# Joining the filter stage and the long-convolution stage of an eight-core diffusion-backbone kernel in one block

## The chip, the cores and the metric

The kernel runs on one Trainium2 chip, on all 8 cores. Six cores share the 1024 latent tokens (172 output tokens each), two share the 256 context tokens. Every core runs the same program on its own tokens, and no core waits for another. The metric is the device time of the slowest core, in microseconds (us).

## The reference

One layer: norm and modulation, an input projection, differential attention, a gated long convolution (Hyena), gates, an output projection and an MLP. The change touches the long convolution and the work that makes its filters:

```python
def _hyena_filters(L, w1, b1, w2, b2, w3, freq):
    ...                                   # a small sine network gives h, times a decay
    two_sided = jnp.concatenate([fwd[:1] + bwd[:1], fwd[1:],
                                 jnp.zeros((1, HYENA_ORDER, D_HYENA), jnp.float32),
                                 bwd[1:][::-1]], axis=0)
    return jnp.fft.rfft(two_sided, axis=0)

def _fftconv(u, hf, bias):
    U = jnp.fft.rfft(uf, n=2 * L, axis=1)
    y = jnp.fft.irfft(U * hf[None], n=2 * L, axis=1)[:, :L]
    return (y + uf * bias.astype(jnp.float32)).astype(u.dtype)

def _hyena(u, ...):
    v, x1, x2 = jnp.split(_short_conv(u, conv_w, conv_b), 3, axis=-1)
    hf = _hyena_filters(L, w1, b1, w2, b2, w3, freq)
    z = x1 * _fftconv(v, hf[:, 0], hy_bias[0])
    return x2 * _fftconv(z, hf[:, 1], hy_bias[1])
```

## The kernel before

The kernel is a row of stages, each a block in which every engine has its own queue of instructions, and which ends when all engines are done. The order is written out by hand. The last three stages are the filters (`fi`), the long convolution (`hy`) and the tail (`tl`: projections and MLP).

All transforms are matmuls with sine and cosine tables. For precision each operand is split into an upper and a lower part (`hi`, `lo`), and one product is three matmuls (`products`, L102 to L104). The upper part is made by ScalarE (ACT) as a copy that rounds, the lower one by VectorE (DVE) or GpSimd (POOL) as a difference.

**Filters.** There are two halves, one for each order of the filter. The first half's operand was made in the stage before. The second half's operand is made here during the first half: matmuls (`fi_tap`), DVE (`pair`, which counts `made` to 4) and then 17 splits, 8 for odd and 9 for even frequencies: `upper` on ACT (L1797) and `lower` on POOL (L1745). Each half has 9 units, which make 17 runs of 6 matmuls, each run into one PSUM bank. I number the runs 0 to 33; the second half is 17 to 33. All units but the fifth of a half have an odd and an even run. ACT scales the odd run into a slot of `ob` (`scale`, L1804), DVE adds and subtracts the even run (`cross`, L1868 and L1871), and SyncE (SP) stores both to the DRAM tensor `s_spec` (L1731). There are `NB` banks for this, 3 before, so run x waits until run x - 3 was read. There are `OB` = 5 slots, so `scale` or `cross` of run x waits until the store of run x - 5 has landed.

**Long convolution.** z (2 MB) is loaded from DRAM in the filters' second half, in 8 parts. Its two halves are added and subtracted (`fold`, L2094 and L2095) and split (`split_fold` on ACT, L2055 and L2056; `fold_low` on DVE, L2099 and L2100), for 4 tiles. Then comes a forward transform of 16 table runs of 12 matmuls each, 3 for each tile; after two runs DVE multiplies by a spectrum loaded from `s_spec`. Then 16 inverse runs, the product with `x1`, four more folds, 16 forward runs, and a last transform to the core's own tokens with the table `owntab` (2.75 MB). A table (512 KB) is loaded by POOL into 4 slots, as soon as the run four before has ended. The attention's head norms run beside it: the squares (ACT, L2066), their sums over partitions (PE, L2002), a square root, and four reciprocals on DVE (L2159), each behind the folds of a tile.

Between the two stages stand the filters' last stores, the block's end, four table loads, two spectrum loads and `x1` (2 MB, L1949).

## Time and profile before

| | |
|---|---|
| median of 3 runs | 1057.3 us (1054.91 to 1133.88) |
| profiled execution | 1059.16 us |
| its slowest core, first to last instruction | 1057.4 us (cores 1039.5 to 1057.4) |
| busy: PE / DVE / ACT / POOL | 87% / 63% / 34% / 10% |
| HBM read / written | 160.07 MB / 21.00 MB |

The profile is of core 0, the slowest. PE is the engine of matmuls. The run's time is 1.8 us more than the span. The granted TensorE clock is given as a share of 2.4 GHz. The stretch of the change is from 561 to 836 us of the span.

### The profile page before, as it was taken

The page shows a single profiled execution, that of the slowest core. Times are in us where ns is not written, and L with a number is a line of the kernel's source. Part 1 is how long each engine was busy: PE and PEld are TensorE (multiplying, and loading weights), DVE is VectorE, ACT ScalarE, POOL GpSimd, SP SyncE. Part 2 cuts the span into 40 slices and gives each one's busy share as a digit, 9 for nine tenths or more (in the row PEclk, how much of TensorE's full clock was granted, in tenths as well). Part 3 has the DMA queues.
Part 4 walks back from the last instruction along what each step waited for, and adds up shares of the span by engine and source line. Part 5 has one row for each costly group of instructions (what it writes and reads, how often), then busy time and mean ns, then how long its engine had stood idle before and what let it go on. Part 6 is the DMA issues. An engine that isn't in the chain of part 4 may idle for free. (4 is left out here: it accounts for less than half of the span.)

```text
span 1057.4 us, 13914 instructions; the slowest of 8 cores (1039.5 to 1057.4 us)
## 1 busy us (share of the span) xinstructions
PE 917.0 (87%) x5302; PEld 805.6 (76%) x5302; DVE 663.9 (63%) x1040; ACT 363.2 (34%) x600; POOL 101.0 (10%) x140
## 2 busy tenths in 40 slices
PE   3485999759999999998985794999798988799996
PEld 1464888648899889897874573888687987799996
DVE  5996556742775657653567745665666147899652
ACT  5543233221433424332341243120111226576540
POOL 0000001010000000001001440332132000000000
PEclk9877888879999999999997786889888988799998
DMA  8925797451343423329535177786477678477730
GB/s 247 332 74 150 202 287 244 129 195 51 110 110 82 113 81 95 91 70 320 159 106 170 69 242 262 231 251 199 137 225 259 229 225 310 127 243 244 265 105 27
DMA packets 59498, 186.86 MB, mean 177 GB/s; under 512 B 8487, under 2 KB 14345, under 8 KB 58922
## 3 DMA queue, kind: packets, MB, share of 16 engines
q1 hardware_dynamic: 45930, 135.70, 40.9%
q0 software_dynamic: 13504, 50.29, 14.9%
q8 instruction: 43, 0.70, 0.3%
q14 instruction: 21, 0.17, 0.0%
HBM read 160.07 MB, written 21.00 MB: 171 GB/s over the span
## 5 line engine op out<-in xcount | busy, mean ns | idle before, releaser
L2377 DVE TENSOR_TENSOR tl_wlo<-hy_raw,tl_whi 128x1024 fp32r<-128x1024 f32 x72 | 86.6, 1220 | 5.5 <-ACT tl_whi L2324 5.5
L2324 ACT ACTIVATE tl_whi<-hy_raw 128x1024 fp32r<-128x1024 f32 x72 | 75.4, 1053 | 25.4 <-PE tl_b L113 16.5
L1440 DVE TENSOR_REDUCE at_nmax<-at_s 86x1 f32<-86x1280 f32 x32 | 46.1, 1481 | 55.3 <-PE at_s L1182 54.1
L102 PE MATMUL own_u<-sequence_hhi,sequence_whi 128*128 128x512 f32 x128 | 55.9, 436 | 23.5 <-DVE ip_folded L795 14.0
L157 DVE TENSOR_TENSOR sequence_wlo<-sequence_raw,sequence_whi 128x1024 fp32r<-128x1024 f32 x36 | 43.6, 1219 | 41.6 <-ACT sequence_whi L152 41.5
L1352 ACT ACTIVATE at_e<-at_s,at_nmax 86x1280 f32<-86x1280 f32 x32 | 42.3, 1324 | 78.2 <-DVE at_nmax L1440 42.1
L102 PE MATMUL at_proj<-sequence_whi,sequence_hhi 128*128 128x256 f32 x224 | 65.5, 292 | 0.0
L152 ACT ACTIVATE sequence_whi<-sequence_raw 128x1024 fp32r<-128x1024 f32 x36 | 37.8, 1061 | 77.4 <-DMA sequence_raw<-in_w_inputs 59.1
L104 PE MATMUL at_proj<-sequence_whi,sequence_hlo 128*128 128x256 f32 x224 | 63.3, 282 | 0.0
L103 PE MATMUL at_proj<-sequence_wlo,sequence_hhi 128*128 128x256 f32 x224 | 63.3, 282 | 0.0
L111 PE MATMUL tl_b<-tl_hop,tl_whi 128*128 128x344 f32 x256 | 47.9, 330 | 7.8 <-DVE tl_hop L2436 7.8
L103 PE MATMUL own_u<-sequence_hlo,sequence_whi 128*128 128x512 f32 x128 | 54.6, 427 | 0.0
L104 PE MATMUL own_u<-sequence_hhi,sequence_wlo 128*128 128x512 f32 x128 | 54.6, 427 | 0.0
L102 PEld LDWEIGHTS own_u<-sequence_hhi,sequence_whi 128*128 128x128 f32 x128 | 27.2, 213 | 30.8 <-issue 23.1
L111 PEld LDWEIGHTS tl_b<-tl_hop,tl_whi 128*128 128x128 f32 x256 | 41.3, 195 | 8.2 <-issue 8.2
L111 PE MATMUL tl_b<-tl_uop,tl_whi 128*128 128x344 f32 x256 | 46.9, 325 | 0.0
L1259 PE MATMUL at_proj<-at_own,at_gw 128*128 128x172 f32 x256 | 43.1, 323 | 3.3 <-DMA at_gw<-in_w_gates 3.1
L1259 PEld LDWEIGHTS at_proj<-at_own,at_gw 128*128 128x128 f32 x256 | 39.1, 196 | 8.2 <-issue 7.0
L102 PEld LDWEIGHTS at_proj<-sequence_whi,sequence_hhi 128*128 128x128 f32 x224 | 42.8, 191 | 2.8 <-issue 2.8
L2063 ACT ACTIVATE hy_gchi<-hy_scr 128x512 fp32r<-128x512 f32 x16 | 10.1, 632 | 98.3 <-DVE hy_scr L2135 98.3
L103 PEld LDWEIGHTS at_proj<-sequence_wlo,sequence_hhi 128*128 128x128 f32 x224 | 42.8, 191 | 0.0
L102 PE MATMUL at_proj<-sequence_hhi,sequence_whi 128*128 128x512 f32 x104 | 42.8, 412 | 0.0
(327 smaller groups left out, 2435.2 us busy)
## 6 DMA issues: line engine op xcount, KB each, us to landing
hy_raw<-in_w_tail SPq DMA_DIRECT2D x84, 512.0 KB, 4.9
hy_tab<-in_hy_tab POOLq DMA_DIRECT2D x48, 512.0 KB, 4.7
sequence_raw<-in_w_inputs SPq DMA_DIRECT2D x20, 512.0 KB, 8.8
ip_wa<-in_w_adaT SPq DMA_DIRECT2D x19, 512.0 KB, 9.2
sequence_raw<-in_w_kv SPq DMA_DIRECT2D x16, 512.0 KB, 4.2
at_gw<-in_w_gates SPq DMA_DIRECT2D x16, 512.0 KB, 5.3
s_spec<-fi_ob SPq DMA_DIRECT2D x28, 256.0 KB, 2.3
hy_spec<-s_spec SPq DMA_DIRECT2D x14, 512.0 KB, 5.3
```

The costliest lines, as they stand in the source:

```text
L102: pe.matmul(out, w_hi, x_hi, start=first, stop=False)
L103: pe.matmul(out, w_hi, x_lo, start=False, stop=False)
L104: return pe.matmul(out, w_lo, x_hi, start=False, stop=last)
L111: pe.matmul(out[:, 0:2], w, x[k], start=first and k == 0, stop=False)
L152: act.activation(g.w_hi[:, j % SLOTS], g.ring.place(j)[:], ACT.Copy).then_inc(g.hi_done, 1)
L157: dve.tensor_tensor(g.w_lo[:, j % SLOTS], g.ring.place(j)[:], g.w_hi[:, j % SLOTS], ALU.subtract).then_inc(g.lo_done, 1)
L1259: mm = pe.matmul(proj[0][:, 0:OW], gw[n % GW][:, k], own[:, k], start=k == 0, stop=k == KD - 1)
L1352: act.activation(out[0:QT], scores[m][0:QT, 0:KEYS], ACT.Exp, bias=nmax[0:QT, m:m + 1], accum_out=total[0:QT, u % 2:u % 2 + 1]).then_inc(e ...
L1440: dve.tensor_reduce(nmax[0:QT, m:m + 1], scores[m][0:QT, 0:KEYS], AX.X, ALU.max, negate=True).then_inc(maxed[m], 1)
L2063: act.activation(gc_hi[:, n % FT], scr[n % 2][:, 0], ACT.Copy).then_inc(g_hi, 1)
L2324: act.activation(w_hi[j % SLOTS][:], raw[j % RAW][:], ACT.Copy).then_inc(hi_done, 1)
L2377: dve.tensor_tensor(w_lo[j % SLOTS][:], raw[j % RAW][:], w_hi[j % SLOTS][:], ALU.subtract).then_inc(lo_done, 1)
```

## The change

Both stages now stand in one block: each engine goes from its filter queue to its long-convolution queue by itself, and what the block's end had ordered is now said by waits (`all_stored`, `banks_read`, `filters_made`). In detail:

- z, four table slots, the two spectrum slots and the first four folds have places that are free in the filters' second half (`HyenaStart`). SP loads z in two parts of 1 MB ahead of the store of run 13 (`Z_AT`), and the first two spectra ahead of the store of run 25. POOL loads the first four tables behind its lower parts.
- The first four folds are made in the second half: behind the unit's `cross` on DVE, with `split_fold` behind the unit's `scale` on ACT, from the fourth unit on (`FOLD_FROM` = 3). They have places of their own, so `fold` no longer waits for the fold two before.
- The 9 even lower parts go from POOL to DVE. `scale` of run 8 goes ahead of ACT's last two odd upper parts. `NB` is 4.
- The norm's sums go behind three pairs of forward runs, the root behind the sixth product, and each reciprocal ahead of its tile's wait for PE.
- `owntab` is loaded in 4 parts (688 KB) during the last inverse and forward runs, `x2` ahead of the third spectrum of the second forward. `x1` is loaded once the last filter matmul and the last store are done.

```diff
@@ filters
-    NB = 3
+    NB = 4
+    Z_AT = R - 4
...
             for x in range(2 * R):
-                if R + 2 <= x < R + 2 + 2 * HT:
+                if x == Z_AT:
                     sp.wait_ge(made, PAIRS)
-                    sp.dma_start(g.z_sb[:, x - R - 2], g.z[0, :, x - R - 2]).then_inc(g.z_in, 16)
+                    for half in range(2):
+                        at = slice(half * HT, (half + 1) * HT)
+                        sp.dma_start(hy.z[:, at], g.z[0, :, at]).then_inc(hy.z_in, 16)
+                elif x == R + 8:
+                    for y in range(R - OB, R):
+                        sp.wait_ge(*stored_by(y))
...
+                    for n in range(2):
+                        hy.load_spec(sp, g, n)
...
-            for i in range(len(SPLITS)):
+            for i in range(ODDS):
                 lower(i)
-            pool.wait_ge(split_lo, len(SPLITS))
+            pool.wait_ge(made, PAIRS)
+            for m in range(HY_SLOTS):
+                hy.load_table(pool, g, m, m)
...
             for u in range(M):
                 scale_unit(M + u)
+                if u >= FOLD_FROM and u - FOLD_FROM < HT:
+                    hy.split_fold(act, u - FOLD_FROM)
...
+            for i in range(ODDS, len(SPLITS)):
+                if i == ODDS + 4:
+                    cross(M)
+                lower_even(i)
+            for u in range(1, M):
+                if UN[u][1] != 2:
+                    cross(M + u)
+                if u == FOLD_FROM:
+                    dve.wait_ge(hy.z_in, 32)
+                if u >= FOLD_FROM and u - FOLD_FROM < HT:
+                    hy.fold(dve, u - FOLD_FROM)
+                    if u > FOLD_FROM:
+                        hy.fold_low(dve, u - FOLD_FROM - 1)
+            hy.fold_low(dve, HT - 1)
@@ long convolution
+            g.filters_made(sp)
             sp.dma_start(x1[:], g.z[1]).then_inc(x1_in, 16)
...
+                if run == FWD_U + 4:
+                    load_own(0)
+                elif run in OWN_PARTS:
+                    if run == OWN_PARTS[0]:
+                        pool.wait_ge(folded, 2 * HT)
+                    load_own(1 + OWN_PARTS.index(run))
...
+                    if n == 3:
+                        squares()
...
+                    dve.reciprocal(sq[:, heads], sq[:, heads]).then_inc(a_inv, 1)
                     dve.wait_ge(runs, FWD_U + 4 * i + 4)
...
-                    heads = slice(i * AQ, (i + 1) * AQ)
-                    dve.reciprocal(sq[:, heads], sq[:, heads]).then_inc(a_inv, 1)
```

SP's queue in the filters, from the end of the first half on. `s_spec<-fi_ob` is a store, `all_z<-s_z` a load of z. Before:

```order
L1731 DMA s_spec<-fi_ob 128x512 x6
L1727 DMA all_z<-s_z 128x512
L1731 DMA s_spec<-fi_ob 128x512
L1727 DMA all_z<-s_z 128x512
L1731 DMA s_spec<-fi_ob 128x512
L1727 DMA all_z<-s_z 128x512
```

Now, from the second store of run 12 (`all_hyspec` is a spectrum slot):

```order
L1804 DMA s_spec<-fi_ob 15x512
L1793 DMA all_z<-s_z 128x2048 x2
L1804 DMA s_spec<-fi_ob 128x512 x12
L1646 DMA all_hyspec_5319<-s_spec 128x1536
L1646 DMA all_hyspec_5320<-s_spec 128x1024
L1804 DMA s_spec<-fi_ob 1x512 x2
```

The loads of z moved from between the stores of runs 19 to 26 to a place ahead of the stores of runs 13 to 24, all at once.

ACT's queue in the filters (`fi_ob` is a `scale`, `sequence_xhi` an upper part). Before:

```order
L1804 ACTIVATE fi_ob<-fi_b,fi_wf 128x512 x4
L1797 ACTIVATE sequence_xhi<-fi_eo 128x512 x8
L1804 ACTIVATE fi_ob<-fi_b,fi_wf 128x512 x5
L1797 ACTIVATE sequence_xhi<-fi_eo 128x512 x9
L1804 ACTIVATE fi_ob<-fi_b,fi_wf 128x512 x9
```

Now, from the same place on (`all_ehi`, `all_ohi` are the upper parts of a fold):

```order
L1870 ACTIVATE sequence_xhi<-fi_eo 128x512 x6
L1877 ACTIVATE fi_ob<-fi_b,fi_wf 128x512
L1870 ACTIVATE sequence_xhi<-fi_eo 128x512 x2
L1877 ACTIVATE fi_ob<-fi_b,fi_wf 128x512 x4
L1870 ACTIVATE sequence_xhi<-fi_eo 128x512 x9
L1877 ACTIVATE fi_ob<-fi_b,fi_wf 128x512 x4
L1659 ACTIVATE all_ehi<-all_e 128x512
L1660 ACTIVATE all_ohi<-all_o 128x512
L1877 ACTIVATE fi_ob<-fi_b,fi_wf 128x512
L1659 ACTIVATE all_ehi<-all_e 128x512
L1660 ACTIVATE all_ohi<-all_o 128x512
L1877 ACTIVATE fi_ob<-fi_b,fi_wf 128x512
```

Each of the four pairs of upper parts stands between two `scale`s; the last pair stands ahead of the `scale` of run 30.

## Rows read from the trace of the kernel before

**Rows 1.** Stretches: length, busy PE, PEld, DVE, ACT, POOL; granted clock, DMA share, GB/s.

```profile
638.20:657.50 19.30, 4.98 (x9) 2.53 (x8) 13.18 (x22) 8.58 (x11) 2.17 (x4) 0.56 0.77 247
...
670.00:690.00 20.00, 20.00 (x78) 16.61 (x77) 13.14 (x21) 3.46 (x6) 7.18 (x9) 0.81 0.83 256
...
710.00:730.00 20.00, 19.87 (x84) 16.05 (x84) 10.11 (x14) 2.36 (x5) 5.96 (x9) 0.94 0.76 239
```

**Rows 2.** PE's matmuls around the stage's end: start, duration, idle before.

```profile
637.84 0.39 PE L104 MATMUL fi_b<-sequence_xhi,fi_tab 128*128 128x512 f32 x1
644.64 4.96 PE L2002 MATMUL hy_b<-hy_sq,all_ones 128*128 128x344 f32 x8 [6.42 <-ACT hy_sq L2066]
657.52 0.80 PE L102 MATMUL hy_b<-hy_ehi,hy_tab 128*128 128x512 f32 x1 [7.92 <-DMA hy_tab<-in_hy_tab]
...
661.31 0.39 PE L102 MATMUL hy_b<-hy_ehi,hy_tab 128*128 128x512 f32 x1
661.54 0.39 PE L103 MATMUL hy_b<-hy_elo,hy_tab 128*128 128x512 f32 x1
```

**Rows 3.** PE, ACT and POOL in the filters; merged rows: start, first to last, count.

```profile
600.23 0.76 PE L102 MATMUL fi_b<-sequence_xhi,fi_tab 128*128 128x512 f32 x1 [6.89 <-ACT fi_ob L1804]
...
599.41 1.25 ACT L1804 ACTIVATE fi_ob<-fi_b,fi_wf 128x512 f32<-128x512 f32 x2
...
611.65 4.80 ACT L1797 ACTIVATE sequence_xhi<-fi_eo 128x512 fp32r<-128x512 f32 x9 [0.73 <-PE fi_b L104]
...
599.06 2.50 POOL L1745 TENSOR_TENSOR sequence_xlo<-fi_eo,sequence_xhi 128x512 fp32r<-128x512 f32 x2 [2.55 <-ACT sequence_xhi L1797]
```

**Rows 4.** DVE: four plain operations in a row, and the `cross` of run 24.

```profile
568.21 2.48 DVE L1842 TENSOR_TENSOR fi_t<-fi_tap,sequence_decay 128x512 f32<-128x512 f32 x4
...
624.62 0.75 DVE L1868 SCALAR_TENSOR_TENSOR fi_ob<-fi_b,fi_wf,fi_ob 128x512 f32<-128x512 f32 x1 [1.32 <-PE fi_b L104]
625.29 0.74 DVE L1871 SCALAR_TENSOR_TENSOR fi_ob<-fi_b,fi_wf,fi_ob 128x512 f32<-128x512 f32 x1
```

**Rows 5.** Transfers issued in 626 to 634 us: count, KB each, us to landing.

```profile
DMA packets 1674, 3.02 MB, mean 377 GB/s; under 512 B 201, under 2 KB 201, under 8 KB 1674
...
s_spec<-fi_ob SPq DMA_DIRECT2D x4, 256.0 KB, 2.6
```

**Rows 6.** Transfers issued in 798 to 820 us.

```profile
hy_owntab<-in_own_tab POOLq DMA_DIRECT2D x1, 2752.0 KB, 12.6
hy_tab<-in_hy_tab POOLq DMA_DIRECT2D x1, 512.0 KB, 4.8
hy_spec<-s_spec SPq DMA_DIRECT2D x1, 512.0 KB, 12.3
hy_x<-s_x SPq DMA_DIRECT2D x1, 344.0 KB, 12.5
```

**Rows 7.** Transfers issued in 640 to 665 us.

```profile
hy_tab<-in_hy_tab POOLq DMA_DIRECT2D x5, 512.0 KB, 16.4
hy_x<-s_z SPq DMA_DIRECT2D x1, 2048.0 KB, 15.7
```

**Rows 8.** PE behind the second folds, and DVE's reciprocal there.

```profile
760.57 0.80 PE L102 MATMUL hy_b<-hy_ehi,hy_tab 128*128 128x512 f32 x1 [3.88 <-DVE hy_olo L2100]
...
763.92 0.80 PE L102 MATMUL hy_b<-hy_ehi,hy_tab 128*128 128x512 f32 x1 [1.71 <-DVE hy_olo L2100]
...
766.65 0.48 PE L102 MATMUL hy_b<-hy_ohi,hy_tab 128*128 128x512 f32 x1
...
760.43 2.30 DVE L2159 RECIPROCAL hy_sq<-hy_sq 128x344 f32<-128x344 f32 x1
```

**Rows 9.** PE at the start of the last transform.

```profile
814.63 0.66 PE L111 MATMUL hy_b<-hy_owntab,hy_gchi 128*128 128x344 f32 x1 [2.65 <-DMA hy_owntab<-in_own_tab]
...
818.15 0.35 PE L111 MATMUL hy_b<-hy_owntab,hy_gshi 128*128 128x344 f32 x1
...
818.42 0.35 PE L111 MATMUL hy_b<-hy_owntab,hy_gchi 128*128 128x344 f32 x1
```

More of the change, by code:

```diff
@@ L1638, in stage_filters @@
         f_hi, f_lo, w3_hi, w3_lo, decay = fs.f_hi, fs.f_lo, fs.w3_hi, fs.w3_lo, fs.decay
[L1639 removed]
+        assert st.place() == fs.at and fs.at <= hy.z_at
         st.sb("came", [P, fs.size // 4])
@@ L1731, in _ @@
                     sp.dma_start(dst, src).then_inc(stored[x % OB], 16)
-            for x in range(2 * R - OB, 2 * R):
-                sp.wait_ge(*stored_by(x))
-            sp.wait_ge(nothing, 32)
+            all_stored(sp)
         @block.gpsimd
@@ L1817, in _ @@
                 upper(i)
-            for u in range(ODD_UNITS, M):
+                if i == ODDS - 3:
+                    scale_unit(ODD_UNITS)
+            for u in range(ODD_UNITS + 1, M):
                 scale_unit(u)
@@ new lines, in stage_hyena @@
+        sq_at = base + branches_end + 3 * FT * tile_
+        sq = st.over("sq", sq_at, [P, HEADS, OW])
+        own_at = sq_at + 4 * HEADS * OW
+        own_tab = st.over("owntab", own_at, [P, OWN_K, 2, OW], F32R)
+        assert own_at + 4 * 2 * OW * OWN_EARLY <= hy.z_at and own_at + 4 * 2 * OW * OWN_K <= hy.tab_at
+        at = base + 102400
+        gs_lo = st.over("gslo", at, [P, FT, CH], F32R)
+        scr = [st.over(f"scr{s}", at + (FT + 4 * s) * tile_, [P, 4, CH]) for s in range(2)]
+        x1_at = at + (FT + 8) * tile_
@@ L1928, in stage_hyena @@
-        tab_in = [st.sem(f"tab_in{s}") for s in range(SLOTS)]
-        spec_in = [st.sem(f"spec_in{s}") for s in range(2)]
-        block = st.block()
-        def spectra(j):
-            return SPEC if j == 0 else 2
+        (runs, fwd_read, g_ready, g_hi, gc_low, gs_low, p_copied, q_read, zdone, own_mm, half_out, oh_sum, oh_done,
+         a_sq, a_sum, a_var, a_std, a_inv, a_scaled) = st.sems(
+            "runs fwd_read g_ready g_hi gc_low gs_low p_copied q_read zdone own_mm half_out oh_sum oh_done "
+            "a_sq a_sum a_var a_std a_inv a_scaled")
@@ L1997, in table, with squares @@
                 return (tab[m % SLOTS][:, h] for h in range(2))
-            pe.wait_ge(a_sq, 1)
-            for a in range(HEADS // AQ):
-                pe.matmul(bank[4 + a][:, 0:AQ * OW], g.ones[:], sq[:, a * AQ:(a + 1) * AQ], start=True, stop=True
-                          ).then_inc(a_sum, 1)
+            def squares():
+                g.banks_read(pe)
+                pe.wait_ge(a_sq, 1)
+                for a in range(HEADS // AQ):
+                    pe.matmul(bank[4 + a][:, 0:AQ * OW], g.ones[:], sq[:, a * AQ:(a + 1) * AQ], start=True, stop=True
+                              ).then_inc(a_sum, 1)
             for o in range(2):
@@ L2137, in _ @@
                         product_low(n - 1)
+                    if n == 4:
+                        for a in range(HEADS // AQ):
+                            dve.wait_ge(a_sum, a + 1)
+                            dve.tensor_scalar(sq[:, a * AQ:(a + 1) * AQ], bank[4 + a][:, 0:AQ * OW], 1.0 / VD, EPS,
+                                              ALU.mult, ALU.add).then_inc(a_var, 1)
                 product_low(o * FT + FT - 1)
@@ L2512, in build @@
             stage_attention(nc, g, h_hi, h_lo, fs)
-        g.z_at = fs.raw_at + 4 * (K_BR * OW + (4 * HT + 8 + 2 + 2 * HT) * CH)
-        g.z_sb, g.z_in = st.over("z", g.z_at, [P, 2 * HT, CH]), st.sem("z_in")
-        stage_filters(nc, g, fs)
-        branches_at = st.place()
-        branches = st.sb("branches", [P, K_BR, OW])
+        assert st.place() == fs.raw_at
+        hy = HyenaStart(st, fs.raw_at)
         with stage(nc, "weights") as ws:
             raw, raw_in = [], [ws.sem(f"raw_in{s}") for s in range(TAIL_RAW)]
-            stage_hyena(nc, g, branches, raw, raw_in)
+            with stage(nc, "spectra") as both:
+                block = both.block()
+                stage_filters(nc, g, block, fs, hy)
+                branches_at = st.place()
+                branches = st.sb("branches", [P, K_BR, OW])
+                stage_hyena(nc, g, block, hy, branches, raw, raw_in)
             stage_tail(nc, g, branches, branches_at, raw, raw_in)
```

192 lines of the change are left out of this document (102 added, 90 removed).

## The prediction

> **What bounds the kernel now.** I read the busy time by stretch first, then PE's waits and its matmuls in order of time, then DVE and ACT beside them, then the landings of the transfers. PE sets the pace: in the forward transforms it is busy for all 20.00 us of a stretch [rows 1]. So a change pays only where PE stands still or where its clock is low. The largest such place is the stage's end: from 638.2 to 657.5 us PE does nothing but the norm's sums, 4.96 us [rows 1, 2]. It waits 6.42 us for the block's end and the squares, and 7.92 us for the first table, and then starts at 1.2 GHz: the nine matmuls up to 661.31 stand 0.42 us apart [rows 2]. In the running stage the spacing is 20/78 = 0.256 us at a granted clock of 0.81, and 20/84 = 0.238 us at 0.94 [rows 1]. Smaller places are 6.89 us in the filters' first half [rows 3], 3.88 and 1.71 us behind the second folds [rows 8] and 2.65 us before the last transform [rows 9].
>
> **1. First half of the filters.** PE stopped at 600.23 - 6.89 = 593.3, since run 11 needs the bank of run 8, whose `scale` stood behind ACT's uppers [rows 3]. Now run 8 is scaled earlier and there are four banks, so runs 11 and 12 go on, until about 596.1. Run 13 needs the `scale` of run 9. That is still behind the last two uppers, which wait for DVE's fourth pair, so it comes at 599.41 as before. PE waits 4.0 instead of 6.9 us and has 24 instead of 36 matmuls left. From 600.2 that is 14 matmuls at 0.42 and 10 at 0.24, to about 608.5; before the half ended at about 611.6, where ACT's nine uppers start [rows 3]. Gain 3.1 us, if nothing else is late.
>
> **2. What z's new place costs.** SP now issues z (2.1 MB) ahead of the stores of runs 13 onward, and POOL issues 2.1 MB of tables when its odd lower parts end, 599.06 + 2.50 = 601.6 [rows 3]. With the stores of runs 9 to 12 (1.0 MB) and run 13's own 0.26 MB, 5.5 MB are to be moved before that store lands, if a queue is served in order. That it is, and that a small transfer beside a large one does not slip through, rows 6 say: 512 KB needed 12.3 us beside the 2752 KB of `owntab`, and the 344 KB behind it 12.5. They give 4.0 MB (with 0.3 MB left of a table) in 12.6 us, 320 GB/s; the best stretch gives 377 [rows 5]. So 14.6 to 17.2 us, plus about 1 us of landing: 617 to 620. I take 618.5. The `cross` of run 18 needs that slot, and run 22 needs the bank of run 18. It starts at 618.5 + 1.4 = 620.0, where PE would have come at 608.5 + 5 runs of 1.54 = 616.2. So PE waits 3.8 us and restarts at 1.2 GHz, as it did after 3.88 us [rows 8]: runs 22 to 24 take 14 x 0.42 + 4 x 0.256 = 6.9 us and end at 626.9. Before, run 24 ended at 624.6, where DVE's `cross` starts [rows 4]. **The gain of step 1 is lost and 2.3 us more.** Ends: without any delay run 24 would end at 621.8 (gain 2.8; the nine lower parts, now on DVE ahead of run 20's `cross`, take about 1 us); with the store at 620 it is a loss of 3.7.
>
> The Trainium skill ("DMA: Bandwidth & Descriptors", Queues, rings and completion order) says that the DMA engines take turns between queues packet by packet and consume one queue's descriptors in the order of its ring. By that rule the stores wait for z but not for all the tables, and rows 6 agree as to the order in the queue, not as to the turns. It changes no term here.
>
> **3. The folds in the second half.** In a unit DVE does `cross` (2 x 0.67 us [rows 4]) and then `fold` (2 x 0.60, the spacing of rows 4's first row); ACT does `split_fold` (2 x 0.53) behind that, and only then the next unit's `scale` (0.56) [rows 3], for which the next `cross` waits. With 0.1 us for each hand-over that is a ring of 1.3 + 1.2 + 1.2 + 0.7 = 4.5 us per unit, where PE needs 12 x 0.256 = 3.1. From the `cross` of run 24 on: 7.3 us to the end of run 27's, 4.5 each to run 29's and run 31's, then 1.3 for run 33's and 1.3 for the last lower parts, 18.9 us, and 0.2 for the start. PE reaches the table's tile 3 after 63 matmuls, 16.1 us. So **a new wait of about 3 us stands where the gap was**, at tile 3 of the first forward run, which goes at 626.9 + 19.1 = 646.0. Before it went at 661.31 [rows 2]. That is 15.3 us. The filters' last stores, the branch to the next queue and the spectra are covered by that wait and by the two runs behind it.
>
> **4. Clock and sums.** PE's clock fell after idle times of 2.65 [rows 9] and 3.88 us, so I expect it to fall here too. It stayed at 1.2 GHz for 3.5 [rows 9] to 6.1 us [rows 8]; against 0.238 us per matmul that costs 1.5 to 2.6 us, or nothing if the clock holds. I take 2.4. The norm's sums now stand between matmuls. Their 4.96 us were at a clock of 0.56 [rows 1]; at the higher clock about half, 2.5 us (upper end 5.0). DVE's part of the norm (1.8 us) and ACT's root lie beside forward runs in which both have room: DVE 13.14 and ACT 3.46 of 20 us [rows 1]. From steps 2 to 4: 15.3 - 2.4 - 2.5 = **10.4 us**.
>
> **5. Second folds.** The reciprocal (2.30 us [rows 8]) no longer stands between the lower parts of tiles 2 and 3, so the wait of 1.71 us goes; that of 3.88 us stays, being `fold` and lower parts of tile 2. The four reciprocals now lie in time in which DVE waits for inverse runs. Since the idle time turns into time at 1.2 GHz, in which four matmuls pass, I count 1.2 us (0.9 to 2.0).
>
> **6. Last transform.** `owntab` in parts arrives before it is needed, so 2.65 us of wait go, and with them the low clock behind it: seven steps at (818.15 - 814.63)/7 = 0.50 instead of 0.27 us, 1.6 us [rows 9]. **4.2 us**, at least 2.7. The late spectrum (12.3 us [rows 6]) also comes earlier; PE does not reach its product before that.
>
> **Sum.** 10.4 + 1.2 + 4.2 = 15.8 us from 1059.16 us, 1043.4 us. The profiled run was 1.9 us above the median of the runs, 1057.3, so I predict 1042 us. The tail starts from the last transform as before and moves as a whole. With each term's ends alone the time is between 1033 and 1047.
>
> **Rivals.**
> *The queue lets the stores through.* Then step 2 gives +2.8 instead of -2.3, and if the clock also holds in step 3, 2.4 more: 1034 to 1037. For it: 256 KB stores landed in 2.6 us while the share of the engines was full [rows 5], but there with never more than two loads of 256 KB ahead. Chance 0.17.
> *Tables come late.* `x1` (2 MB in long rows) used to lie in the gap. Beside it a table took a median of 16.4 us to land, where alone 4.8 [rows 6, 7]; a slot allows three runs, 9.2 us. Now `x1` goes out behind the last store, about 649, beside tables 5 to 7. One table 4 us late and the low clock after that is 6 us, and a part of `owntab` ahead of a table may take 2 more: 1050. Against it: only `x1` itself, 6 to 7 us of transfer, competes with two tables, not with four tables and two spectra. Chance 0.18.
> *The clock takes it back.* 710 to 730 ran at 0.94, 84 matmuls for 78 [rows 1]. If with less idle time ahead the whole inverse (47 us) is granted 0.81, that is 47/20 x 1.4 = 3.3 us: 1045. The Trainium skill ("TensorE: Matmul & The Clock Gate", What's actually happening) states that dense matmuls on several cores of a die take it to 13/16 of the clock while the load lasts. The 0.81 of the forward stretch agrees, the 0.94 of as dense an inverse does not. Chance 0.10.
> *Slower.* The same starving, but lasting: if each table beside `x1` and beside the four parts of `owntab` lands as in rows 7, PE waits 16.4 - 9.2 = 7 us behind `x1` and 2 to 3 us for each part, each with a restart at 1.2 GHz: some 19 us, 1061. It decides from 16 us of such waits in all. Against it: forward stretches move 256 GB/s where 320 to 377 were reached [rows 1, 5], so a part of 0.7 MB is caught up in some 8 us. Chance 0.04.
> *Forecast.* 0.51, within 1038 to 1047.
>
> **Range and chances.** 2% is about what a measurement of this kernel can tell from no change: 21 us, that is 1036. Only the first rival crosses it: 0.18 faster, 0.79 within, 0.03 slower (the last rival and what I have not thought of). For 8 in 10 the range must take in the first rival's nearer times and the late tables: 1034 to 1052.
>
> **What the profile after would show.** PE: a wait of about 4 us before run 13 and one of 3 to 5 us before run 22, ended by a store's landing or a `cross`; stores behind z landing in 10 us or more; about 3 us before the first forward run's tile 3, ended by DVE's lower parts; no wait for the first table. Eight sums of some 0.3 us each between forward runs. No 1.71 us wait behind the second folds, and no wait for `owntab`. I am wrong if run 22 goes without a wait, if the ring of step 3 does not form, or if PE waits for tables after `x1`.

## The result, and the profile after

| | |
|---|---|
| median of 5 runs, before | 1057.3 us (1054.59 to 1133.88) |
| median of 5 runs, after | 1043.99 us (1040.23 to 1048.61) |
| ratio | 0.9886, 95% interval 0.9841 to 0.9931 |
| profiled execution after | 1043.93 us, slowest core 1 with 1042.2 us |

Some executions are disturbed and take some per cent longer; the ratios and readings leave them out, while the medians as printed take in all. The time lies 2 us above the forecast of 1042, inside the range. Step 2 was mis-sized, though, waits for tables came that the sum had put at nothing, and part of the 13 us belongs to the chip and the execution and not to the change, as a second pair of profiles shows below.

All readings of time are taken from a core's first filter matmul (561.29 us on core 0 before, 562.91 us on core 1 after), because the cores reach it at different times. "Tile 3" is the tenth matmul of the first forward run, which step 3 counts to; "the stretch" ends with the tail's first matmul.

The stretches on core 1 after, to be laid beside [rows 1]: the hole at 638.2 is largely filled with matmuls now (55 for 9).

```profile
638.20:657.50 19.30, 15.64 (x55) 12.12 (x55) 12.24 (x20) 5.27 (x8) 1.06 (x2) 0.78 0.58 185
670.00:690.00 20.00, 20.00 (x76) 15.90 (x75) 12.04 (x20) 2.30 (x4) 6.60 (x8) 0.84 0.72 214
710.00:730.00 20.00, 19.90 (x87) 15.94 (x86) 11.05 (x13) 2.74 (x5) 5.57 (x9) 1.00 0.83 243
```

PE's waits from the first half to behind the first table runs, after. The first row answers to [rows 3], the last but one to [rows 2].

```profile
601.66 0.76 PE L102 MATMUL fi_b<-sequence_xhi,fi_tab 128*128 128x512 f32 x1 [4.65 <-ACT fi_ob L1877]
616.10 0.47 PE L102 MATMUL fi_b<-sequence_xhi,at_tab 128*128 128x512 f32 x1 [3.33 <-ACT fi_ob L1877]
618.49 0.79 PE L102 MATMUL fi_b<-sequence_xhi,at_tab 128*128 128x512 f32 x1 [0.73 <-DVE fi_ob L1948]
624.79 0.51 PE L102 MATMUL fi_b<-sequence_xhi,fi_tab 128*128 128x512 f32 x1 [0.55 <-DVE fi_ob L1948]
629.11 0.50 PE L102 MATMUL fi_b<-sequence_xhi,fi_tab 128*128 128x512 f32 x1 [1.32 <-DVE fi_ob L1948]
...
642.72 0.52 PE L102 MATMUL fi_b<-sequence_xhi,fi_tab 128*128 128x512 f32 x1 [1.05 <-ACT fi_ob L1877]
651.10 0.55 PE L102 MATMUL hy_b<-all_ehi,all_hytab 128*128 128x512 f32 x1 [2.61 <-DVE all_olo L1666]
...
667.51 0.55 PE L102 MATMUL hy_b<-all_ohi,all_hytab 128*128 128x512 f32 x1 [2.40 <-DMA all_hytab<-in_hy_tab]
```

The wait of 4.65 us is that of step 1 (4.0 forecast), that of 2.61 us at tile 3 is that of step 3 (about 3). Instead of one wait of 3.8 us before run 22 there are six from 616 to 643 (one, of 0.32 us, not shown), and they begin three runs earlier, before run 19. On cores 0, 2, 4 and 5 a wait of 3.4 to 4.4 us does stand before run 22, as forecast, but beside 2.1 to 3.1 us before run 19. Behind the waits before runs 19, 20 and 22 stand a `scale` on ACT (run 15) and two `cross`es on DVE (runs 16 and 18) that wait for stores; the `cross` of run 24, the fourth row, waits for one as well:

```profile
615.27 0.69 ACT L1877 ACTIVATE fi_ob<-fi_b,fi_wf 128x512 f32<-128x512 f32 x1 [9.99 <-DMA s_spec<-fi_ob]
...
617.02 0.75 DVE L1945 SCALAR_TENSOR_TENSOR fi_ob<-fi_b,fi_wf,fi_ob 128x512 f32<-128x512 f32 x1 [6.50 <-DMA s_spec<-fi_ob]
...
623.32 0.75 DVE L1945 SCALAR_TENSOR_TENSOR fi_ob<-fi_b,fi_wf,fi_ob 128x512 f32<-128x512 f32 x1 [2.48 <-DMA s_spec<-fi_ob]
...
632.12 0.75 DVE L1945 SCALAR_TENSOR_TENSOR fi_ob<-fi_b,fi_wf,fi_ob 128x512 f32<-128x512 f32 x1 [1.75 <-DMA s_spec<-fi_ob]
...
638.20 0.75 DVE L1945 SCALAR_TENSOR_TENSOR fi_ob<-fi_b,fi_wf,fi_ob 128x512 f32<-128x512 f32 x1 [0.95 <-issue]
...
642.66 0.75 DVE L1945 SCALAR_TENSOR_TENSOR fi_ob<-fi_b,fi_wf,fi_ob 128x512 f32<-128x512 f32 x1 [0.65 <-issue]
...
647.12 0.75 DVE L1945 SCALAR_TENSOR_TENSOR fi_ob<-fi_b,fi_wf,fi_ob 128x512 f32<-128x512 f32 x1 [0.65 <-issue]
```

The transfers issued from 600 to 620 us after, in the columns of [rows 5]:

```profile
DMA packets 1704, 5.59 MB, mean 280 GB/s; under 512 B 222, under 2 KB 222, under 8 KB 1460
...
all_hytab<-in_hy_tab POOLq DMA_DIRECT2D x4, 512.0 KB, 9.7
all_z<-s_z SPq DMA_DIRECT2D x2, 1024.0 KB, 12.9
...
s_spec<-fi_ob SPq DMA_DIRECT2D x3, 224.0 KB, 8.8
s_spec<-fi_ob SPq DMA_DIRECT2D x3, 30.0 KB, 10.6
```

A store that took 2.6 us takes 8.8 to 10.6 (the landings that the trace gives are those of run 12's store). The ACT row is the `scale` of run 15: its slot is that of run 10, whose store was issued *ahead* of z. So the stores are late already beside the tables, and not only behind z. The packets of 608 to 612 us on this core show what happens there; q0 is POOL's queue with the tables, q1 is SP's (packets, MB, share of the 16 engines' time):

```profile
q0 software_dynamic: 260, 0.95, 70.4%
q1 hardware_dynamic: 263, 0.48, 36.0%
```

The two queues get the same number of packets (260 and 263), but a packet of a table is twice as large, so the tables get 0.95 MB and the stores 0.48. From 604 to 614 us POOL's queue moves 2.07 MB and SP's 1.13 MB, which is not yet all of the 1.3 MB of stores ahead of z. The last of these stores land at 615.2 and 617.5.

The last three rows of DVE's fence are the ring of step 3: 642.66 - 638.20 = 647.12 - 642.66 = 4.46 us (4.5 forecast), and from the `cross` of run 24 (632.12) to tile 3 (651.10) 18.98 us pass (18.9 and 0.2 forecast). Behind tile 3 most matmuls stand 0.43 us apart, in the low level of the clock, until 654.76, 3.7 us long.

The norm's sums, the second folds and the start of the last transform, after, to be laid beside [rows 2], [rows 8] and [rows 9]:

```profile
672.04 3.05 PE L2099 MATMUL hy_b<-hy_sq,all_ones 128*128 128x344 f32 x8
674.60 0.75 PE L102 MATMUL hy_b<-all_ehi,all_hytab 128*128 128x512 f32 x1
...
755.28 0.80 PE L102 MATMUL hy_b<-all_ehi,all_hytab 128*128 128x512 f32 x1 [3.87 <-DVE all_olo L1666]
...
803.43 0.39 PE L104 MATMUL hy_b<-all_ehi,all_hytab 128*128 128x512 f32 x1
803.66 0.32 PE L111 MATMUL hy_b<-hy_owntab,hy_gchi 128*128 128x344 f32 x1
```

From the first sum to the next matmul are 674.60 - 672.04 = 2.56 us. They are one block, not eight between runs. The wait of 3.87 us behind the second folds stays, that of 1.71 us is gone, and the last transform starts without a wait.

Where the two slowest cores differ (core 0 before, core 1 after, us):

| piece | before | after | difference | forecast |
|---|---|---|---|---|
| to the `cross` of run 24 | 63.3 | 69.2 | +5.9 | +2.3 |
| to tile 3 | 100.0 | 88.2 | -11.8 in all | -15.3 in all |
| tile 3 to the first inverse matmul | 47.4 | 54.2 | +6.8 | +4.9 |
| inverse, to the end of the second folds' wait | 51.8 | 50.0 | -1.8 | 0 |
| to the start of the last transform | 54.1 | 48.4 | -5.7 | -3.8 |
| last transform | 19.0 | 17.3 | -1.7 | -1.6 |
| stretch | 274.6 | 260.4 | -14.2 | -15.8 |

Between the last transform and the tail's first matmul lie 2.3 us more, the same before and after.

Of the spans' 15.2 us the other 1.0 lies outside: +1.6 ahead of the stretch, -2.6 in the tail.

### The profile page after: what moved, and what is told of

Its sections match the earlier page's. It is cut to its first block and busy times, and to the rows that moved or that the text cites. A ratio compares the mean times of both kernels' runs of the same rounds, so it can differ in the third digit from the quotient of the medians.

```text
span 1042.2 us, 13893 instructions; the slowest of 8 cores (1010.8 to 1042.2 us)
## 1 busy us (share of the span) xinstructions
PE 913.9 (88%) x5302; PEld 802.2 (77%) x5302; DVE 668.8 (64%) x1049; ACT 362.1 (35%) x600; POOL 91.7 (9%) x134
## 5 line engine op out<-in xcount | busy, mean ns | idle before, releaser
L104 PE MATMUL at_proj<-sequence_whi,sequence_hlo 128*128 128x256 f32 x224 | 63.3, 282 | 0.0
L103 PE MATMUL at_proj<-sequence_wlo,sequence_hhi 128*128 128x256 f32 x224 | 63.3, 282 | 0.0
L111 PE MATMUL tl_b<-tl_hop,tl_whi 128*128 128x344 f32 x256 | 47.6, 329 | 7.8 <-DVE tl_hop L2513 7.8
```

Source lines behind the costliest of these rows:

```text
L103: pe.matmul(out, w_hi, x_lo, start=False, stop=False)
L104: return pe.matmul(out, w_lo, x_hi, start=False, stop=last)
L111: pe.matmul(out[:, 0:2], w, x[k], start=first and k == 0, stop=False)
```

## The experiments

Nine altered kernels ran, and beside them the changed kernel twice and the kernel before once more, unaltered; they ran on three chips, A, B and C ("this call" in an expectation means the runs on its chip). Besides the ratio to the kernel before I give the marks of each profile as medians of its eight cores, us from the first filter matmul. In all twelve profiles the granted clock in the inverse was 1.00 on every core, so the marks can be laid side by side, but only within 2 to 3 us: after_again, after_third, x1_parts and own_late do the same up to tile 3, and reach it at 86.1 to 88.9. The ratios can be compared only within a chip.

| kernel (chip) | filters' end | tile 3 | last transform, start | stretch |
|---|---|---|---|---|
| before / after, first pair | 75.9 / 83.1 | 97.2 / 88.3 | 248.3 / 239.5 | 270.2 / 259.3 |
| z_parts (A) | 81.6 | 87.0 | 230.2 | 249.8 |
| tab_late (A) | 79.4 | 85.7 | 228.6 | 248.2 |
| z_tab (A) | 75.6 | 82.6 | 226.3 | 245.9 |
| ring_open (A) | 80.8 | 86.3 | 230.0 | 249.7 |
| after_again (B) | 82.6 | 88.0 | 231.7 | 251.3 |
| x1_parts (B) | 80.8 | 86.1 | 229.3 | 248.9 |
| own_late (B) | 81.6 | 86.9 | 235.3 | 256.3 |
| best (B) | 75.6 | 80.2 | 223.7 | 243.4 |
| before_again (C) | 75.3 | 97.3 | 240.6 | 262.0 |
| after_third (C) | 83.0 | 88.9 | 232.9 | 252.6 |
| fold_late (C) | 79.9 | 92.6 | 234.1 | 253.7 |
| nb3 (C) | 85.0 | 87.7 | 231.6 | 251.2 |

### What starves the stores: z_parts, tab_late, z_tab

z_parts loads z in 8 parts of 256 KB, one ahead of each store of runs 13 to 20:

```diff
-                if x == Z_AT:
+                if Z_AT <= x < Z_AT + 2 * HT:
                     sp.wait_ge(made, PAIRS)
-                    for half in range(2):
-                        at = slice(half * HT, (half + 1) * HT)
-                        sp.dma_start(hy.z[:, at], g.z[0, :, at]).then_inc(hy.z_in, 16)
+                    sp.dma_start(hy.z[:, x - Z_AT], g.z[0, :, x - Z_AT]).then_inc(hy.z_in, 16)
...
-                    dve.wait_ge(hy.z_in, 32)
+                    dve.wait_ge(hy.z_in, 16 * 2 * HT)
```

> z is loaded in 8 parts of 256 KB, one ahead of each store from run 13 to run 20, instead of 2 MB at once ahead of run 13's store; nothing else is changed. Measure: the time from a core's first filter matmul to its first tail matmul, median of the 8 cores (the stretch): 270.2 us before, 259.3 us in the changed kernel. Theory of the queue (a store waits for all bytes ahead of it in SP's queue): the store of run 13 has 0.26 MB of z ahead instead of 2.1 MB, so the cross of run 18 comes some 5 us earlier, PE's wait for the banks before run 22 (up to 4.4 us) shrinks to under 1 us and the stretch to 256 to 258 us. Rival (the common bandwidth of 4.2 MB of z and tables, or the nine lower parts on DVE, sets it): the same bytes go in the same time, the waits only move to later runs and the stretch stays at 258.5 to 260 us.

tab_late lets POOL's four tables wait for run 24 to be multiplied; z_tab does both.

```diff
-            pool.wait_ge(made, PAIRS)
+            pool.wait_ge(spec_mm, R + 8)
             for m in range(HY_SLOTS):
```

> The first four tables of the long convolution (2.1 MB, GpSimd's queue) are issued when run 24 of the filters has ended, some 20 us later than in the changed kernel; nothing else is changed. Theory that the tables share the bandwidth with the stores: the stores of runs 9 to 12 land in 3 to 5 us instead of 8 to 10, ScalarE's scale of run 15 no longer waits, PE's waits near run 19 (2 to 3.3 us) and before run 22 shrink by 3 to 6 us together, the stretch is 254 to 257 us. Rival (z ahead in the same queue alone holds up the stores): the wait near run 19 goes but the one before run 22 stays at about 4 us, the stretch is 257 to 259 us. If the tables then come late for the first forward run, a wait for a table stands there again and the stretch is above 260 us.

> Both z_parts and tab_late: z in 8 parts, one ahead of each store from run 13 on, and the four tables issued behind run 24. If stores are held up by both transfers, no wait longer than 1 us is left between run 14 and run 31, and the stretch is 252 to 255 us. If one of them explains all, it is no better than the better one of the two alone.

Measured: z_parts 1037.58 us, ratio 0.9892 (0.9864 to 0.9921); tab_late 1034.52 us, 0.9847 (0.9808 to 0.9886); z_tab 1031.37 us, 0.9826 (0.9801 to 0.9851), all beside 1049.62 us for the kernel before. The transfers issued from 598 to 620 us in z_parts (core 0):

```profile
all_hytab<-in_hy_tab POOLq DMA_DIRECT2D x4, 512.0 KB, 9.5
...
s_spec<-fi_ob SPq DMA_DIRECT2D x3, 224.0 KB, 9.7
s_spec<-fi_ob SPq DMA_DIRECT2D x3, 30.0 KB, 10.5
```

and in tab_late (core 0):

```profile
all_z<-s_z SPq DMA_DIRECT2D x2, 1024.0 KB, 8.1
s_spec<-fi_ob SPq DMA_DIRECT2D x7, 256.0 KB, 2.1
s_spec<-fi_ob SPq DMA_DIRECT2D x3, 224.0 KB, 2.9
s_spec<-fi_ob SPq DMA_DIRECT2D x3, 30.0 KB, 3.1
```

With the tables in the way the stores take 9.7 to 10.5 us however z is cut; without them 2.1 to 3.1, although z still goes in two pieces of 1 MB. So the tables, in POOL's queue, are what makes the stores ahead of z late. The packets of z_parts say the same as those of the changed kernel: in 608 to 614 us 448 of the tables (1.64 MB) and 381 of SP's queue (0.64 MB).

z costs something as well, but in another way. In tab_late a wait of 1.4 to 4.1 us stays before run 22 on every core (with up to 2.0 us before run 21), the store behind z, as step 2 had it. In z_parts no core waits before run 22, but the waits before run 19 (1.8 to 3.8 us) stay. The `cross` of run 24 comes at 64.6 with the tables late and at 60.3 with z cut as well, so z costs 4.3 us there. z in parts alone gives 67.3, which shows nothing by itself: seven profiles of kernels that load here as the changed one does have 67.1 to 69.35. Step 2 had put the undelayed end at 621.8 - 561.3 = 60.5. Before it was 63.3 on core 0. The whole price of the early loads is thus 9 us at run 24 (69.35 - 60.3), where I had reckoned 5.1 (621.8 to 626.9). At tile 3 it is 88.9 - 82.6 = 6.3 us, since in z_tab DVE's ring comes first (PE waits 3.5 to 6.8 us there) and on core 5 the first fold waits 0.9 us for z. z_tab is not free of waits as expected, either: 1.3 us stay before run 24 and up to 2.2 before run 29.

The stretches of z_parts, tab_late and z_tab all lie under the ranges expected, since these started from the 259.3 us of the first profile, and the changed kernel did not run on chip A. Against its 251.3 and 252.6 on the other two chips z_parts is 1.5 to 2.8 us shorter, tab_late 3.1 to 4.4 and z_tab 5.4 to 6.7; the theories had, from 259.3, 1.3 to 3.3, 2.3 to 5.3 and 4.3 to 7.3. With that scatter the first is not shown by its time. On chip A itself the intervals of z_tab and z_parts do not overlap.

### The ring: ring_open

```diff
-                if u >= FOLD_FROM and u - FOLD_FROM < HT:
-                    hy.split_fold(act, u - FOLD_FROM)
+                if 1 <= u - FOLD_FROM <= HT:
+                    hy.split_fold(act, u - FOLD_FROM - 1)
```

> ScalarE makes the upper parts of a fold one unit later, behind the next unit's scale, so that scale no longer waits for DVE's fold; nothing else is changed. Theory of step 3 (a ring of cross, fold, split_fold and scale of 4.5 us per unit): the waits of 1.05 us before run 32 and of 2.6 to 3.3 us before tile 3 of the first forward run shrink to under 0.7 us together, since DVE alone needs 3.7 us in three units against PE's 3.1; PE's clock then doesn't fall there, and the stretch is 255 to 257 us. Rival (DVE itself, with its lower parts and crosses, is what is late): the wait before tile 3 stays above 2 us and the stretch at 258.5 to 260 us.

ACT scales the next odd run ahead of the upper parts. Measured: 1038.03 us, ratio 0.9886 (0.9855 to 0.9917). DVE on core 6:

```profile
642.26 0.75 DVE L1945 SCALAR_TENSOR_TENSOR fi_ob<-fi_b,fi_wf,fi_ob 128x512 f32<-128x512 f32 x1
...
645.99 0.75 DVE L1945 SCALAR_TENSOR_TENSOR fi_ob<-fi_b,fi_wf,fi_ob 128x512 f32<-128x512 f32 x1
...
649.71 0.75 DVE L1945 SCALAR_TENSOR_TENSOR fi_ob<-fi_b,fi_wf,fi_ob 128x512 f32<-128x512 f32 x1
...
651.78 0.75 DVE L1945 SCALAR_TENSOR_TENSOR fi_ob<-fi_b,fi_wf,fi_ob 128x512 f32<-128x512 f32 x1 [0.66 <-DMA s_spec<-fi_ob]
```

The period falls from 4.46 to 3.73 us, which is DVE's six operations alone: the ring was real, and it closed over ACT. The wait before run 32 is gone, but the one at tile 3 stays (2.6 to 4.4 us), as the rival had it: DVE's own work is the next bound. From the `cross` of run 24 to tile 3 17.2 us pass instead of 19.0 (medians of the cores). In time the gain is not shown: the ratio equals the 0.9886 of the changed kernel's first measurement, and the stretch is 1.6 to 2.9 us shorter than on the other chips.

### The loads behind the border: x1_parts and own_late

x1_parts loads `x1` in 8 parts of 256 KB behind the spectra 2 to 9; own_late loads `owntab` in one piece at its old place.

```diff
-            sp.dma_start(x1[:], g.z[1]).then_inc(x1_in, 16)
             for n in range(2, NF):
...
                 hy.load_spec(sp, g, n)
+                if n < 2 + 2 * HT:
+                    sp.dma_start(x1[:, n - 2], g.z[1, :, n - 2]).then_inc(x1_in, 16)
...
-                dve.wait_ge(x1_in, 16)
+                dve.wait_ge(x1_in, 16 * 2 * HT)
```

> x1 (2 MB) is loaded in 8 parts of 256 KB, each behind one spectrum of the first forward transform, instead of in one piece behind the last store; nothing else is changed. Theory (tables starve beside x1's long rows): PE's wait for a table some 13 to 16 us behind tile 3 (0.4 to 4 us, in six of eight cores) goes to zero, and the stretch is 2 to 3 us shorter than in the changed kernel's run of this call. Rival (the first forward runs ask for more than the DMA engines move, whatever x1 does): a wait for tables of the same sum stays, spread over later runs.

```diff
-                if run == FWD_U + 4:
-                    load_own(0)
-                elif run in OWN_PARTS:
...
+            pool.wait_ge(folded, 2 * HT)
+            pool.dma_start(own_tab[:], g.d["own_tab"]).then_inc(own_in, 16)
             for j in range(done, FT):
...
-            pe.wait_ge(own_in, 16 * OWN_K // OWN_EARLY)
+            pe.wait_ge(own_in, 16)
```

> owntab (2.75 MB) is loaded in one piece at its old place, behind the last table, instead of in four parts; nothing else is changed. Step 6 of the prediction: PE's wait of 2.7 to 5.7 us before the last transform is back, with its low clock behind it, so the last transform lasts 19 instead of 17.3 us and the stretch is 4 to 6 us longer than in the changed kernel's run of this call. Rival (the parts cost as much as they save, by waits for tables and spectra in the second forward transform): the stretch is the same within 1 us.

> The changed kernel once more, unaltered, so that the others of this call have it on their own chip. Its stretch (first filter matmul to first tail matmul, median of the 8 cores) was 259.3 us; on a chip where the kernel before is faster by 0.7% it should be 250 to 259 us. Every theory expects a ratio to the kernel before of 0.984 to 0.993, as measured.

Measured: x1_parts 1049.16 us, ratio 0.9894 (0.9842 to 0.9945); own_late 1062.57 us, 0.9949 (0.9898 to 1.0); all beside 1061.25 us for the kernel before. The changed kernel itself, after_again, has a median of 1083.03 us (1048.44 to 1122.78) here; no ratio can be had from that, and I use its profiled execution, 1048.44 us, for the marks alone. In x1_parts the table wait that stood 11 to 17 us behind tile 3 on most cores is gone, and waits of 0.4 to 2.2 us stand 34 to 54 us behind it instead; the time from tile 3 to the last transform is the same (143.1 against 143.7 us). The stretch as a whole is 2.4 us shorter, as the theory had it, but 1.9 us of that lie ahead of tile 3, where nothing was changed. So cutting `x1` moves the shortage and doesn't end it, as the rival had it. In own_late (core 4) the wait and the low clock behind it are back:

```profile
796.05 0.43 PE L111 MATMUL hy_b<-hy_owntab,hy_gchi 128*128 128x344 f32 x1 [4.90 <-DMA hy_owntab<-in_own_tab]
...
796.40 0.54 PE L111 MATMUL hy_b<-hy_owntab,hy_gchi 128*128 128x344 f32 x1
...
796.89 0.56 PE L111 MATMUL hy_b<-hy_owntab,hy_gchi 128*128 128x344 f32 x1
```

The step from one upper product to the next is 0.49 us there, 0.27 in the changed kernel. The stretch is 256.3 - 251.3 = 5.0 us longer. That is step 6 by itself, 4.2 forecast. It is a net value: the parts cost something too, for in after_again PE waits 0.6 to 2.0 us for a table in the second forward transform on seven cores, and in own_late on none.

### Where the gain at the border comes from: fold_late, nb3

fold_late puts the first four folds behind the last `cross`, and their `split_fold` on ACT behind the last `scale` (not shown in the diff); all else stays as in the changed kernel.

```diff
-                if u == FOLD_FROM:
-                    dve.wait_ge(hy.z_in, 32)
-                if u >= FOLD_FROM and u - FOLD_FROM < HT:
-                    hy.fold(dve, u - FOLD_FROM)
-                    if u > FOLD_FROM:
-                        hy.fold_low(dve, u - FOLD_FROM - 1)
+            dve.wait_ge(hy.z_in, 32)
+            for n in range(HT):
+                hy.fold(dve, n)
+                if n:
+                    hy.fold_low(dve, n - 1)
             hy.fold_low(dve, HT - 1)
```

> The changed kernel, but z's first four folds and their splits stand behind the last cross of the filters on VectorE and behind the last scale on ScalarE (one block, tables, spectra and z in place as in the change). Theory (the gain at the stage's border comes from the folds made in the second half): without the ring the filters end 1 to 3 us earlier, at 80 to 82; then VectorE has 1.4 us of cross and some 10 us of folds and lower parts ahead of tile 3, which goes at 91 to 94 instead of 88, with a longer time at the low clock: 4 to 6 us slower than the changed kernel. Rival (what the folds gain in the one place they take from the filters in the other, through the ring): 0 to 2 us slower, so that nearly all of the gain at the border is that of the joined block and the early tables.

```diff
-    NB = 4
+    NB = 3
```

> The changed kernel with three banks for the filters' products instead of four. Theory (step 1 of the prediction): TensorE stops one run earlier in the first half, its wait there is 5.5 to 6 us instead of 4.0 to 4.6, and one run earlier again at the starved cross of run 18, so the filters end 1.5 to 3 us later and the whole is 1.5 to 3 us slower. Rival: the stores behind z set the second half whatever ends the first, so the first half's loss is hidden and only the second bank's 1.5 us or less shows: 0 to 1.5 us.

> The changed kernel, unaltered, as the mark for the other kernels of this call: ratio to the kernel before 0.985 to 0.993; on the medians of the cores the filters end at 82 to 83.5 us from their first matmul, tile 3 goes at 87.5 to 88.5 and the last transform ends at 247 to 257.

Measured beside 1050.3 us for the kernel before: after_third 1041.56 us, ratio 0.9929 (0.9902 to 0.9956); fold_late 1043.84 us, 0.994 (0.9921 to 0.9959); nb3 1039.63 us, 0.9924 (0.9897 to 0.9952). PE in fold_late (core 0, where the last stores were late as well):

```profile
652.50 0.77 PE L102 MATMUL hy_b<-all_ehi,all_hytab 128*128 128x512 f32 x1 [7.64 <-DVE all_olo L1666]
```

Tile 3 goes at 92.6, within the expected 91 to 94. But the filters end 3.1 us sooner without the ring, and from tile 3 to the inverse 45.7 instead of 47.6 us pass: no core waits for a table there, since the tables have had more time. The stretch is only 1.1 us longer (2.0 counted from the `cross` of run 24, up to which both kernels do the same), and the ratios can't be told apart: the rival holds and my theory of 4 to 6 us falls. **The folds in the second half are worth 1 to 2 us**; the rest belongs to the joined block with z and the first tables in place, of which no run here gives the shares.

nb3 goes against its theory in the end: the filters do end 2.0 us later (85.0 against 83.0), as it had it, but the stretch is 1.4 us shorter, not 1.5 to 3 longer. PE on core 1:

```profile
644.39 0.50 PE L102 MATMUL fi_b<-sequence_xhi,fi_tab 128*128 128x512 f32 x1 [1.24 <-ACT fi_ob L1877]
648.85 0.50 PE L102 MATMUL fi_b<-sequence_xhi,fi_tab 128*128 128x512 f32 x1 [1.24 <-ACT fi_ob L1877]
653.21 0.50 PE L102 MATMUL hy_b<-all_ehi,all_hytab 128*128 128x512 f32 x1 [0.66 <-DVE all_olo L1666]
653.54 0.40 PE L103 MATMUL hy_b<-all_elo,all_hytab 128*128 128x512 f32 x1
653.78 0.40 PE L104 MATMUL hy_b<-all_ehi,all_hytab 128*128 128x512 f32 x1
```

With three banks PE cannot run ahead of the ring. It waits 1.24 us in each unit instead of 3.3 us in one piece at tile 3, and the matmuls behind the 0.66 us stand 0.24 us apart at once, on all eight cores. In after_third the low clock behind tile 3 costs 1.5 to 2.6 us on five cores and nothing on three. So the fourth bank buys a head start that ends at tile 3, where PE waits for DVE in either kernel, and on most cores some of it goes to the clock as well. In time the two can't be told apart (0.9924 and 0.9929). In after_third itself tile 3 came at 88.9, 0.4 us above the range expected; the rest lay within.

### Scatter or change: before_again

> The kernel before, unaltered, for one profile on the same chip as the changed one. In the first pair of profiles the time from tile 3 of the first forward run to the last transform was the same before and after (medians of the cores 151.1 and 151.2 us), although the changed kernel has the norm's sums (3.05 us), a table wait of some 2 us and a low clock behind it in there, and only 1.7 us less of a wait. Theory: the granted clock in the inverse was higher and gave some 4 us back because of the change; then here too the two differ by less than 1.5 us. Rival: that was the chip's or the execution's own scatter; then here the kernel before is 3 to 5 us shorter between these two marks, and the stretch gains only 5 to 8 us instead of 11.

One profile of the kernel before (1052.48 us) on the chip of after_third. From tile 3 to the last transform the pair differs by 1.2 us (medians of the cores 143.6 and 144.8), so the number that the first theory gave came out. Its reason did not, and the gain in the stretch, 9.4 us, lies between the rival's 5 to 8 and the 11 of the first pair. Stretches of core 1, before_again and after_third, columns as in [rows 1]:

```profile
655.00:700.00 45.00, 38.68 (x158) 31.71 (x159) 28.89 (x49) 9.55 (x14) 13.06 (x17) 0.89 0.85 270
700.00:750.00 50.00, 49.86 (x220) 40.96 (x219) 31.75 (x43) 7.97 (x15) 13.98 (x22) 1.00 0.78 233
```

```profile
655.00:700.00 45.00, 41.27 (x164) 33.08 (x163) 27.16 (x45) 6.20 (x11) 13.57 (x18) 0.90 0.80 245
700.00:750.00 50.00, 49.90 (x218) 40.45 (x217) 32.55 (x42) 11.17 (x18) 14.08 (x22) 1.00 0.80 240
```

The kernel before, too, has an inverse at 1.00 here, where its first profile had 0.92 to 0.96 on six cores. The unaltered kernel's time from tile 3 to the last transform is 151.3 us in one profile and 143.6 in the other, 7.7 us apart, about half of the forecast gain. So the 1.8 us that the inverse gained in the first pair are not the change's. What keeps the piece's length in the second pair is the waits: tile 3 to the inverse +5.8 us (sums, table wait and low clock), inverse +0.8, inverse to the last transform -6.3, in which the wait for `owntab` has 3.75 to 5.17 us here and not 2.65. The second pair in all: tile 3 -8.4, +5.8, +0.8, -6.3, last transform -1.8 (medians of each piece, which need not add up); the stretch 262.0 - 252.6 = **9.4 us shorter**, where the slowest cores of the first pair had 14.2 and its medians 10.9.

### Put together: best

z_tab, ring_open, x1_parts, and the last lower parts of the folds ahead of run 33's `cross`; only this last piece is shown:

```diff
             for u in range(1, M):
+                if u == M - 1:
+                    hy.fold_low(dve, HT - 1)
                 if UN[u][1] != 2:
                     cross(M + u)
...
-            hy.fold_low(dve, HT - 1)
```

> All that the theories ask for: z in 8 parts between the stores, the four tables behind run 24, ScalarE's upper parts of a fold one unit later, the last lower parts of the folds ahead of run 33's cross, and x1 in 8 parts. If the three causes are independent, their gains add: no wait above 1.5 us between run 14 and the last transform except the one behind the second folds (3.9 us), a stretch 9 to 14 us shorter than in the changed kernel's run of this call. If DVE's own work (crosses, folds, lower parts) is what limits the second half, the wait before tile 3 stays at 2 us or more and the gain is 5 to 8 us.

Measured: ratio 0.9799 (0.9699 to 0.9898); median 1054.39 us (1035.84 to 1073.27), beside 1061.25 (1053.03 to 1102.78) of the kernel before. The stretch is 8.0 us shorter than that of the changed kernel on the same chip, which is the rival's 5 to 8 us: at tile 3 PE still waits 1.4 to 4.1 us for DVE. By its ratio alone best can't be told from the changed kernel, as its interval rests on two executions and overlaps the 0.9841 to 0.9931 of the first measurement. The interval of z_tab (0.9801 to 0.9851) lies under the 0.9902 to 0.9956 of after_third and overlaps that of the first measurement only at its end; the changed kernel was not measured on the chip of z_tab. That both are better than the changed kernel thus rests on the marks (6 and 8 us of stretch, with 2 to 3 us of scatter) and, for z_tab, on these ratios from different chips.

## Why the prediction came out as it did

**Step 1** was right in the wait (4.0; 4.65 measured, 4.4 to 4.7 on other cores with a single wait) and in the gain: the first half ends 47.1 instead of 50.3 us behind its first matmul, 3.2 us sooner (3.1 forecast; 2.4 by the medians of the cores). Step 2 swallowed it, as forecast. That the fourth bank adds to the whole gain is not seen: nb3 is not measurably slower.

**Step 2 is the step that failed in size.** The forecast was 2.3 us lost at run 24, 3.7 at worst; 5.9 were lost, and the late stores cost 9 us there against z_tab. I had let only the stores behind z wait, and had taken the stores of runs 9 to 12, ahead of z, to land in time. They took 9 to 10 us beside the tables of another queue, so the waits begin at run 14's `cross` (4.78 us for the store of run 9 on core 1), run 15's `scale` and run 16's `cross`, not at run 18's. [Rows 6] could have warned me: the 512 KB and 344 KB that needed 12.3 and 12.5 us stood in SP's queue, and `owntab` in POOL's. I had read them as order in one queue.

The Trainium skill ("DMA: Bandwidth & Descriptors", Queues, rings and completion order) has the engines take turns between queues packet by packet. The trace agrees: 260 packets against 263 in 608 to 612 us. I had dropped that rule as one that changes no term, and it changes this one. Turns by packets are not equal shares of the bytes, as a table's packet is twice a store's: while 2.07 MB of tables pass, SP's queue moves 1.13 MB, and the stores ahead of z are 1.3 MB. The last of them land about when the last table does, at 615 to 617.5. Beside `owntab` in the kernel before the turns were less even, 24 packets of SP's queue against 78 of POOL's in 804 to 808 us.

**Step 3** was right in its mechanism to 0.2 us: 4.46 us per unit, 18.98 us to tile 3, a wait of 2.61 us. Tile 3 came 3.5 us later than forecast because run 24 did. The 15.3 us were also too large as a typical value: core 0 before had tile 3 at 100.0, the median core at 97.2, for its first tables landed late. And the reason for the gain was not seen: fold_late, without these folds, has all but 1 to 2 us of it.

**Step 4**: sums 2.5 forecast, 2.56 measured. Low clock at tile 3 for 3.7 us: 9 matmuls in 3.66 us, where 9 x 0.235 are 2.1, cost 1.6 us, 2.4 forecast. On core 3 the same wait of 2.61 us cost nothing, so the step held on seven of eight cores.

**Step 5**: the 1.71 us wait is gone, the one of 3.87 stays. In the second pair the piece is 6.3 us shorter with some 4.8 us of `owntab` in it, which leaves 1.5 for this step (1.2 forecast; the table waits beside the parts of `owntab` are in it). **Step 6**: 2.65 us of wait and 1.65 of low clock gone, 4.3 in all (4.2 forecast), and 5.0 by own_late.

**The rivals.** *Tables come late* happened in small: `x1` beside tables 5 to 7 (12.6 us for `x1`, 9.8 for a table) made a wait of 2.40 us and a low clock behind it on core 1, and of up to 4.5 us on cores of after_third; I had said that PE waiting for tables after `x1` would make me wrong, and on this point I was. *The stores slip through*: they do once the tables are late, but not in this kernel. *The clock takes it back* is refuted: 0.96 to 1.00 in the inverse after. The Trainium skill ("TensorE: Matmul & The Clock Gate", Seeing it yourself) has dense work on three cores of a die take the clock to 13/16 while it lasts; rows at 0.81 to 0.84 in the first forward runs agree, and an inverse as dense, at 1.00 on all cores of three chips, does not. *Slower*: no.

So the forecast of 1042 us holds as a number with the help of things that it did not reckon with. On the slowest cores step 2 and the table wait took some 5.5 us more, and 1.6 us were lost ahead of the stretch; the inverse's clock (1.8), the second forward (1.9) and the tail (2.6) gave most of it back. The inverse's part, for one, is not the change's. On chip C the kernel gained 0.7% (7.5 us of 1050), and not 1.1%, though the two intervals overlap. What sets the clock of an execution I can't settle from these runs.

## What to carry to other kernels

Ask of a load that is moved to an earlier time what else is in flight then on *any* queue, and who waits for those small transfers: here bulk tables issued early in one queue more than tripled the landing of stores in another, because queues take turns by packets and the tables' packets are larger. That took 3 to 4 us of the gain, and 5 to 7 together with z ahead of the stores; issuing the tables later and z in parts got most of it back. Undo each piece of a large change by itself before keeping it: here the folds are worth 1 to 2 us and the fourth bank nothing that can be measured. And take the expected gain from the median of the cores and from more than one profile, as the same kernel's stretch differed by 8 us between two executions on different chips.

## What the runs showed of the hardware that I had not expected

- A store of 224 KB that lands in 2.9 us with no table in flight lands in 8.8 to 9.7 beside four tables of 512 KB in another queue, at 280 GB/s on average; the 30 KB store behind it needs 10.5.
- With a table stream (3.65 KB a packet) and a store stream (1.8 KB) in two queues, the packets came one for one (260 and 263 in 4 us), and the bytes two to one.
- Single idle times of 0.66 to 0.67 us at tile 3 left the spacing of the next matmuls at 0.23 to 0.24 us on all eight cores of nb3. One of 2.6 to 4.3 us there was followed by matmuls at 0.43 us, 1.4 to 2.6 us lost, on seven of the eight cores in the first profile after, and on five of eight in after_third: 3.3 us of idle time cost 1.5 us on core 1 and nothing on core 0.
- The inverse transform, the densest part (x215 to x220 matmuls in 50 us), ran at a granted clock of 1.00 on all cores in one profile of the kernel before and at 0.92 to 0.96 on six of them in another.
